# PEER decoder block: queue worked off in two more places, three lent slots, 16 carried expert steps

## The diff under test

`settle(0)` and `settle(1)` make TensorE run its queued expert steps, all or all but one, in the second trunk. Slots 5, 2 and 3 of `kv_space` join the ring from row 0 and leave it at rows 124, 124 and 198; ScalarE waits for their last row before it writes keys or values there, and the keys are laid out by block so that each block has a slot of its own. `CARRY` takes 16 expert steps from those laid before the third `choose` place of the second trunk and adds them to those laid after it.

```diff
--- before.py
+++ after.py
@@ -45,6 +45,7 @@
 ROWS = 17
 X_UNTIL = 283
 KV_FROM = 292
+EARLY_UNTIL = {5: 124, 2: 124, 3: 198}
 XKV_FROM = 500
 BANKS = 4
 TOKEN_BANK = 4
@@ -57,6 +58,7 @@
 PE_LAG = 8
 EARLY = 8
 FINAL_FROM = NBLK * PH - 2
+CARRY = 16
 LAG = 2
 SCRATCH = 1920
 EPS = 1e-6
@@ -193,6 +195,7 @@
 
     out = [(("row", k), 0, ALL_ROWS) for k in range(ROWS)]
     out += [(("x", b), 0, X_UNTIL) for b in GROUPS[-1]]
+    out += [(("unfilled", k), 0, until) for k, until in EARLY_UNTIL.items()]
     out += [(("kv", k), KV_FROM, ALL_ROWS) for k in range(6)]
     return out + [(("xkv", k), XKV_FROM, ALL_ROWS) for k in range(4)]
 
@@ -206,6 +209,7 @@
     line = [n for n, (_, first, _) in enumerate(spaces) if first == 0]
     for row in range(ALL_ROWS):
         line[0:0] = [n for n, (_, first, _) in enumerate(spaces) if first == row and row]
+        line = [n for n in line if spaces[n][2] > row]
         while spaces[line[0]][2] <= row:
             line.pop(0)
         n = line.pop(0)
@@ -269,8 +273,8 @@
             where = where + places[g + 1][:starts[g + 1]]
         else:
             heads = EARLY
-        total = heads * HEAD_STEPS
-        first = blocks[0] * PH * HEAD_STEPS
+        total = heads * HEAD_STEPS + (CARRY if g + 1 == len(GROUPS) else 0) - (CARRY if g + 2 == len(GROUPS) else 0)
+        first = blocks[0] * PH * HEAD_STEPS - (CARRY if g + 1 == len(GROUPS) else 0)
         whole, seen, done = sum(share for *_, share in where), 0.0, 0
         for gg, i, share in where:
             seen += share
@@ -341,7 +345,7 @@
         w_ring = sb("w_ring", [P, W_SLOTS, DC * CW])
         rows = sb("rows", [P, ROWS, D])
         kv_space = sb("kv_space", [P, 6, D])
-        k_mla = kv_space[0:QK, 0:4, :].rearrange("p a (b n) -> p (a b) n", n=SEQ)
+        k_mla = kv_space[0:QK, 0:4, :].rearrange("p a (h n) -> p a h n", n=P)
         v_mla = kv_space[:, 4:6, :].rearrange("p a (c h d) -> p (a c) h d", c=2, h=H)
         r_state = sb("r_state", [P, RH, RD])
         xkv_space = sb("xkv_space", [P, 4, D])
@@ -424,7 +428,7 @@
         best_c = sb("best_c", [P, TOPK], U32)
         split = sb("split", [P, 2, TOPK], U32)
 
-        spaces = {"row": rows, "x": h_sb, "kv": kv_space, "xkv": xkv_space}
+        spaces = {"row": rows, "x": h_sb, "kv": kv_space, "unfilled": kv_space, "xkv": xkv_space}
         ring = [spaces[name][:, k, :] for (name, k), *_ in row_spaces()]
 
         def const(name):
@@ -494,6 +498,13 @@
         def tile(*name):
             return tiles[name]
 
+        def used_at(row):
+
+            head, own = divmod(row, 2 * TOPK)
+            if own < TOPK or own - TOPK in DVE_PICKS[head]:
+                return dve_used, dve_done(head, own)
+            return pe_used, pe_done(head, own - TOPK)
+
         block = ctx.enter_context(nc.Block())
 
 
@@ -551,6 +562,12 @@
                 experts(later[:now])
                 del later[:now]
                 place[0] = place[0] + 1 if (g, place[0] + 1) in plan else 0
+
+            def settle(left):
+
+                now = max(0, len(later) - left)
+                experts(later[:now])
+                del later[:now]
 
             def turn_over(tl, src, n, rows_out=P):
 
@@ -638,6 +655,8 @@
             for g, blocks in enumerate(GROUPS):
 
                 left_operand("mix_t", blocks, normed, lambda b: norm_no[("mix", b)] + 1)
+                if g:
+                    settle(0)
                 for c in range(3):
                     rows_product(g, "in", c, CW if c < 2 else QR + KVR + ROPE - 2 * CW, blocks, "mp", "mix_t")
                     hook(g)
@@ -657,6 +676,8 @@
                     if g == 0 and j == 0:
                         for n in range(MEM_FIRST):
                             memory_product(n)
+                    if g and j:
+                        settle(1)
                     pe.wait_ge(lora_normed.sem, b + 1)
                     for i, n in ((0, 3), (1, 2)):
                         tl = open_tile(("lora_t", b, i))
@@ -696,7 +717,7 @@
                                 pe.wait_ge(*tile("k_t", b, h // 4).free)
                                 pe.wait_ge(*tile("q_t", b, h // 4).free)
                             tl = open_tile(("s", b, h))
-                            pe.matmul(tl.ap[:, 0:(b + 1) * P], q_t[0:QK, h, :], k_mla[:, h, 0:(b + 1) * P],
+                            pe.matmul(tl.ap[:, 0:(b + 1) * P], q_t[0:QK, h, :], k_mla[:, 0:b + 1, h, :],
                                       start=True, stop=False)
                             pe.matmul(tl.ap[:, b * P:(b + 1) * P], ident, const("causal"),
                                       start=False, stop=True).then_inc(tl.full[0], 1)
@@ -1036,6 +1057,8 @@
                         tl = tile("q", b, i)
                         act.wait_ge(*tl.full)
                         empty(tl, q_cat[:, 4 * i:4 * i + 4, :], tl.ap[:, 0:4 * QK].rearrange("p (c n) -> p c n", c=4))
+                    if b == GROUPS[-1][0]:
+                        act.wait_ge(*used_at(LAST_ROW[SPACE_NO[("unfilled", 5)]]))
                     for i in range(2):
                         tl = tile("kv", b, i)
                         kv = tl.ap[:, :].rearrange("p (c n) -> p c n", c=4)
@@ -1043,10 +1066,12 @@
                         link(nc.scalar.activation(k_cat[:, 4 * i:4 * i + 4, 0:NOPE], kv[:, :, 0:NOPE], ACT.Copy))
                         empty(tl, v_mla[:, b, 4 * i:4 * i + 4, :], kv[:, :, NOPE:NOPE + VD])
                     hook(g)
+                    if b in EARLY_UNTIL:
+                        act.wait_ge(*used_at(LAST_ROW[SPACE_NO[("unfilled", b)]]))
                     for i in range(2):
                         tl = tile("k_t", b, i)
                         act.wait_ge(*tl.full)
-                        empty(tl, k_mla[:, 4 * i:4 * i + 4, b * P:(b + 1) * P],
+                        empty(tl, k_mla[:, b, 4 * i:4 * i + 4, :],
                               tl.ap[0:QK, :].rearrange("p (c n) -> p c n", c=4))
                     for i in range(2):
                         tl = tile("q_t", b, i)
@@ -1556,12 +1581,7 @@
         @block.gpsimd
         def _(pool):
             def row_used(row):
-
-                head, own = divmod(row, 2 * TOPK)
-                if own < TOPK or own - TOPK in DVE_PICKS[head]:
-                    pool.wait_ge(dve_used, dve_done(head, own))
-                else:
-                    pool.wait_ge(pe_used, pe_done(head, own - TOPK))
+                pool.wait_ge(*used_at(row))
 
             def slot_free(head, row):
 
```

## What the kernel has to compute

```python
h = h + hybrid_mixer(rmsnorm(h, g_mix), ...)
h = h + memory_cross_attention(rmsnorm(h, g_xattn), ...)
h = h + peer_ffn(rmsnorm(h, g_ffn), w_pq, sub_keys, u_experts, v_experts)
return rmsnorm(h, g_final)

def peer_ffn(a, w_pq, sub_keys, u_experts, v_experts):
    q = (t @ w_pq).reshape(T, 8, 2, 128)
    s = einsum('thpd,pkd->thpk', q, sub_keys)
    top_s, top_i = top_k(s, 16)
    cand = top_s[:, :, 0, :, None] + top_s[:, :, 1, None, :]
    best_s, best_c = top_k(cand.reshape(T, 8, 256), 16)
    expert = i1 * 128 + i2            # of the chosen pairs
    gate = softmax(best_s)
    ...
    act = gelu(einsum('thkd,td->thk', u_experts[expert], t))
    return einsum('thk,thkd->td', gate * act, v_experts[expert])
```

## The kernel as it stood

| | before |
|---|---|
| median of 3 runs | 1853.48 us (1850.27 to 1854.13) |
| the profiled execution: time / span | 1855.09 us / 1853.3 us |
| DVE, PE, POOL, ACT busy | 1316.6, 1280.4, 1009.6, 395.8 us |
| DMA moved | 623.09 MB, mean 336 GB/s; 72.4% of the 16 engines' span is the gathers' queue |
| u row, dot product on DVE (L1262) | 374 in `rows`, mean 1218 ns |
| granted TensorE clock, mean | 0.849 |

### Its profile

One profiled execution on the slowest core, in us unless ns is written; L12 is line 12 of the kernel. 1 busy time (PEld: TensorE's weight loads), 2 busy tenths in 40 slices (PEclk: granted clock), 3 DMA queues, 4 the chain that ended last, 5 costly groups with the idle time before them and its releaser, 6 DMA issues. The chain is left out here.

```text
span 1853.3 us, 16613 instructions
## 1 busy us (share of the span) xinstructions
PE 1280.4 (69%) x4534; PEld 835.0 (45%) x4534; DVE 1316.6 (71%) x2758; ACT 395.8 (21%) x1013; POOL 1009.6 (54%) x1030
## 2 busy tenths in 40 slices
PE   7799899947857868788668696486666554344433
PEld 6588677734525434466446474243332221111111
DVE  1101322289998796678898887789789998977776
ACT  4422212211112433322212212111112210100201
POOL 0000000067672674777676765667767777777773
PEclk9899999979978979799889898787787777777777
DMA  6132322389996898999999999899999999999997
GB/s 212 58 137 93 135 93 89 117 346 420 386 401 223 311 396 322 407 417 420 420 421 419 421 420 421 341 375 419 420 368 408 404 403 408 420 420 420 420 420 301
DMA packets 166283, 623.09 MB, mean 336 GB/s; under 512 B 23216, under 2 KB 23472, under 8 KB 157232
## 3 DMA queue, kind: packets, MB, share of 16 engines
q0 software_dynamic: 147744, 537.99, 72.4%
q1 hardware_dynamic: 18448, 84.06, 12.1%
HBM read 619.88 MB, written 2.10 MB: 336 GB/s over the span
## 5 line engine op out<-in xcount | busy, mean ns | idle before, releaser
L1594 POOL DMA_INDIRECT rows<-in_u_experts,expert x374 | 377.9, 1010 | 544.3 <-DVE expert L1368 404.3
L529 PE MATMUL psum<-rows,diag 128*128 128x512 f32 x832 | 409.2, 641 | 224.8 <-ACT diag L948 155.8
L1262 DVE CUSTOM_DVE_ANT_0 rows<-rows,psum 128x1024 f32<-128x1024 f32 x374 | 439.7, 1218 | 18.6 <-DMA rows<-in_u_experts,expert 14.0
L1594 POOL DMA_INDIRECT rows<-in_v_experts,expert x368 | 353.5, 961 | 159.4 <-issue 89.1
L529 PEld LDWEIGHTS psum<-rows,diag 128*128 128x128 f32 x832 | 165.9, 206 | 436.3 <-issue 228.0
L607 PE MATMUL psum<-a_t,w_ring 128*128 128x256 f32 x768 | 174.3, 386 | 4.8 <-DVE a_t L1225 4.5
L1279 DVE SCALAR_TENSOR_TENSOR h_sb<-rows,pick_w,h_sb 128x1024 f32<-128x1024 f32 x121 | 155.6, 1286 | 22.7 <-DMA rows<-in_v_experts,expert 18.3
L607 PEld LDWEIGHTS psum<-a_t,w_ring 128*128 128x128 f32 x768 | 148.4, 194 | 31.1 <-issue 10.2
L593 PE MATMUL psum<-w_ring,a_t 128*128 128x256 f32 (+1 forms) x704 | 152.8, 378 | 1.9 <-DVE a_t L1225 1.6
L593 PEld LDWEIGHTS psum<-w_ring,a_t 128*128 128x128 f32 x704 | 132.6, 194 | 23.8 <-issue 6.7
L529 PE MATMUL psum<-kv_space,diag 128*128 128x512 f32 x180 | 95.8, 671 | 59.9 <-ACT diag L948 31.1
(11 more groups left out here) (167 smaller groups left out, 1636.1 us busy)
## 6 DMA issues: line engine op xcount, KB each, us to landing
w_ring<-in_w SPq DMA_DIRECT2D x70, 1024.0 KB, 6.9
rows<-in_u_experts,expert POOLq DMA_INDIRECT x374, 8.0
rows<-in_v_experts,expert POOLq DMA_INDIRECT x368, 8.6
w_ring<-in_w SPq DMA_DIRECT2D x4, 576.0 KB, 3.6
h_sb<-in_x SPq DMA_DIRECT2D x4, 512.0 KB, 5.9
out<-h_sb SPq DMA_DIRECT2D x4, 512.0 KB, 7.5
kv_space<-in_v_experts,expert POOLq DMA_INDIRECT x88, 8.9
kv_space<-in_u_experts,expert POOLq DMA_INDIRECT x86, 9.2
```

The costliest lines, as they stand in the source:

```text
L529: ins = pe.matmul(banks[SUM_BANK + i][:, :], diag[:, (turn_no - 1) % DIAGS, :], ring[s][:, i * 512:(i + 1) * 512], start=start, stop=stop)
L1262: nc.vector.tensor_tensor_reduce(out=ring[s], in0=ring[s], in1=t_psum, scale=1.0, scalar=0.0, op0=ALU.mult, op1=ALU.add, accum_out=dots[:, ...
L1594: nc.gpsimd.indirect_dma_start(ring[s], None, table[0], bass.IndirectOffsetOnAxis(ap=expert[:, head, k:k + 1], axis=0)).then_inc(row_in[s] ...
```

## Forecast, written ahead of the run

The prediction took the stream of expert rows to bound the kernel from about 380 us on. 1853.5 - 10 - 4 - 2 - 6 = 1831.5 us, with some given back at VectorE 1835 us, range 1817 to 1853.

## On the chip

Change in run time: +0.21%.

| | before | after |
|---|---|---|
| median of 20 runs each | 1854.02 us (1849.90 to 1861.60) | 1858.68 us (1853.57 to 1860.79) |
| ratio | | 1.0021, 95% interval 1.0012 to 1.0030 |
| span of the profiled execution | 1853.3 us | 1856.1 us |

What follows compares the result with a forecast made beforehand.

Steps and rivals of the forecast that it cites:

- first hole: Start of the second trunk, 570 to 620 us, stream at 193 GB/s: working off TensorE's queue gives back 10 us.
- second hole: 670 to 720 us, stream at 335 GB/s, GpSimd waiting for slots TensorE holds: 4 us of 10 won back.
- lent slots: Before row 198, three lent slots smooth the stream; two have gone by 570 to 620 us: 2 us gain.
- carried steps: At the second trunk's choice, 16 VectorE steps taken from before it shorten the 19.26 us list wait: 6 of 14 us.
- The stream of rows as what bounds the end: From about 380 us on, a microsecond won for the stream should reach the end, if VectorE keeps up.
- The other side: TensorE waits in settled places for rows in flight; the 19 us wait grows about 8 us: 1861 us; slower, chance 0.12.

## Review

### Why the prediction was wrong

Forecast were 1835 us and four gains: 10 us from the first hole, 4 from the second, 2 from the slots, 6 from the carried steps. The kernel came out about 4 us slower (ratio 1.0021). The main cause is the carried steps, expert steps moved from before the second trunk's choice to behind it: alone they cost 12.7 us (ratio 1.0061), where 6 us of gain were forecast, and they more than eat up the 10.2 us (0.9944) that the two settled places, where TensorE works off its queue, and the lent slots bring together.

**The stream of rows as what bounds the end: right only where slots are free.** It was said that a microsecond won for the stream reaches the end as long as VectorE keeps up. With the queue worked off and the slots but no carried steps, the lead of 13.6 us at row 288 did reach the end. With the carried steps the leads did not: 14.6 us at row 224 were 4.0 at row 288, and 17.2 us at row 544 were gone at row 640. The condition was read off one busy number. What has to keep up is VectorE and TensorE together, each working in order and each waiting for the other.

**The first hole, 10 us: no gain.** It was said that TensorE's queue of up to 8 rows, worked off at the start of the second trunk, gives back 8 x 1.24 us. This is TensorE's timeline there, before and then with the queue worked off (and the lent slots, no carried steps):

```profile
564.24 1.12 PE L558 MATMUL psum<-cst,mix 128*128 128x128 f32 x4 [18.29 <-DVE key_i L1339]
566.92 9.55 PE L593 MATMUL psum<-w_ring,a_t 128*128 128x256 f32 x32 [1.57 <-DVE a_t L1225]
576.31 1.88 PE L529 MATMUL psum<-h_sb,diag 128*128 128x512 f32 x4
578.03 3.60 PE L529 MATMUL psum<-rows,diag 128*128 128x512 f32 x8
581.46 7.07 PE L593 MATMUL psum<-w_ring,a_t 128*128 128x256 f32 x32
588.37 7.03 PE L529 MATMUL psum<-rows,diag 128*128 128x512 f32 x16
```

```profile
561.35 1.12 PE L575 MATMUL psum<-cst,mix 128*128 128x128 f32 x4 [18.27 <-DVE key_i L1364]
562.26 11.48 PE L540 MATMUL psum<-rows,diag 128*128 128x512 f32 x24
573.57 13.98 PE L610 MATMUL psum<-w_ring,a_t 128*128 128x256 f32 x64
587.38 1.88 PE L540 MATMUL psum<-rows,diag 128*128 128x512 f32 x4
589.10 4.51 PE L610 MATMUL psum<-w_ring,a_t 128*128 128x160 f32 x32
593.45 7.03 PE L540 MATMUL psum<-rows,diag 128*128 128x512 f32 x16
```

TensorE has been idle 18 us when the trunk begins. Four of these records on `diag` make one row. With the queue worked off it uses six waiting rows at once, in 11.48 us (three rows in the changed kernel, not 8); but the next place only fills the emptied queue again, so that two projections now come in one piece of 13.98 us, and the rows queued since stand behind that. The rows are 5.0 us ahead at row 128, before the hole, and 4.7 at row 160, after it; with the slots alone, and no queue worked off, they are 6.8 and 6.5 us ahead. GpSimd's waits for TensorE in 560 to 625 us fell only from 40.1 to 36.8 us. The longest wait moved from row 132 to row 141.

**The second hole, 4 us: mis-sized.** The same call before the second block's projections, with one step kept, took the wait at row 209 from 14.95 to 2.86 us and put the stream 17.2 us further ahead between rows 192 and 224; 6.9 of them were lost again by row 288. Here the queued rows are used right before the second block's projections, with no place in between that could fill the queue again. About 10 us are left to the end, so the sum for the queue, 14 us, was some 4 us too high and its two places were the wrong way round.

**The lent slots, 2 us:** alone they made no difference that can be measured (0.9991, 0.9973 to 1.0009); a gain of 2 us lies within that interval.

**The carried steps, 6 us of gain: the step that failed.** It was said that 16 steps x 1.22 us of VectorE's time, taken from before the choice, are about the 19.26 us that GpSimd waits for the first expert list, and that 6 us of them are kept. Three things in it were wrong.

The steps are not 16 passes of VectorE. With the carried steps alone VectorE does 253 dot products and 115 additions of rows before the list, in the kernel before 256 and 119. That is 3 x 1.22 + 4 x 1.29 = 8.8 us less; the other moved steps are TensorE's and one of weights.

The list did not come earlier: at 1163.27 us for 1163.87, and at 1152.20 for 1152.53 in the pair with the queue and the slots. In the kernel with the carried steps alone VectorE stands 9.00 us for TensorE's key scores before this list, where it stood 3.57 us before; no run isolates why the 8.8 us do not show. The wait of GpSimd shrank to 6.70 us because the rows came later to it. With the carried steps alone they go from 3.0 us ahead at row 224 to 14.6 us late at row 448, and in this stretch GpSimd waits 20.1 us for slots of TensorE, where it waited 2.7: fewer rows have been used at each place of the trunk, and slots come free later. The kernel with the queue and the slots but no carried steps is still 12.7 us ahead at row 448, so this loss belongs to the carried steps. It does not reach the end, as the wait for the list swallows it: row 512 starts 0.6 us earlier than before. So the shorter wait is no gain by itself. Only the second list, 11.8 us earlier, won 5.6 us by row 544.

The wait for the first list was not idle time of the kernel. While GpSimd stood still, VectorE and TensorE worked through the rows in the ring, and behind the choice GpSimd found the slots free. The kernel before has next to no slot waits from 1195 to 1345 us, and with VectorE's products halved there it gained nothing measurable (0.9991). With the queue and the slots but no carried steps this wait even grew, to 23.88 us, in a kernel that is 10 us faster. With the 16 steps carried over, 19 rows of the 27 slots are still unused when the list comes (3 rows of u, 5 of v on VectorE, 11 of v on TensorE), where the kernel before has 8, and from row 544 on the stream runs at the pace of the two engines that use them: 21.7 us are lost between rows 544 and 640. In the changed kernel the two longest slot waits there are these (timeline of GpSimd):

```profile
1278.60 0.94 POOL L1614 DMA_INDIRECT rows<-in_v_experts,expert  x1 [5.14 <-PE psum L540]
...
1316.75 0.94 POOL L1614 DMA_INDIRECT rows<-in_u_experts,expert  x1 [6.41 <-PE psum L540]
```

and this is what TensorE does around the end of the second of them:

```profile
1301.89 3.78 PE L540 MATMUL psum<-rows,diag 128*128 128x512 f32 x4 [16.79 <-ACT diag L969]
1305.46 8.31 PE L624 MATMUL psum<-a_t,w_ring 128*128 128x256 f32 x32
1313.61 0.61 PE L851 MATMUL psum<-sk,scratch 128*128 128x128 f32 x4
1314.06 15.62 PE L540 MATMUL psum<-rows,diag 128*128 128x512 f32 x36
```

It stands 16.79 us for a diagonal, then does a projection of 8.31 us and a score product, and only then the 36 records of nine rows in one run of 15.62 us, as the kernel holds up to 8 of its steps back in the queue. VectorE's next key scores stand behind such runs; it waits 16.5 us for them from 1195 to 1345 us. The Trainium skill, in "PSUM — Partial Sum Buffer", section "Engine vs sequencer instructions", states that matmuls start and complete in program order. The trace agrees: the slots of the nine rows come free only after the 8.31 us of a projection that has nothing to do with them.

That the work of the two engines is what takes the lead away behind the choice is shown: from row 544 to row 640 the changed kernel loses 21.5 us; with VectorE's products halved behind the choice it loses 2.2 us there and took 1842.94 us (0.9938), and with TensorE's additions halved it loses 7.9 us and took 1845.70 us (0.9932), where uncut its ratio is 1.0021. That it is the one engine alone is refuted by the same two runs. By which chain of waits the 11 further unused rows turn into 21 us is read from the trace, not shown by a run.

**The other side** was named as TensorE waiting in the settled places for rows in flight, 1861 us. The time was near by luck, the way was not: the two settled places and the slots together gained. The actual way, more unused rows in the ring behind the choice, was seen ("the moved rows keep 16 slots longer") and priced at less than it cost.

### What to carry to other kernels

A producer's wait for its input is a cost at a ring only if the consumers stand too. If they use the time to empty the ring, a fuller ring can turn the wait that was taken away into slot waits. When such a wait gets shorter, look whether what it waits for came earlier or the producer came later: here the list stood still and the rows were late. Before moving work across such a point, follow the same row numbers through both timelines and see where a lead is made and where it is spent. And when a change has several parts, run each alone: here two parts were worth 10 us and the third took them back.

### What the runs showed of the hardware

512 KB gathers, issued one by one, kept the DMA engines at 420 GB/s, one row in 1.24 us, with GpSimd busy 0.94 us for most of them (means by group 0.96 to 1.01 us). The Trainium skill, in "DMA: Bandwidth & Descriptors", section "Bandwidth", has 341 GB/s for a single transfer of 1 MB from GpSimd. The trace goes above it with transfers of half the size. In it six or seven are under way at once (8.0 to 8.6 us from issue to landing at 1.24 us apart); no run varied their number. Halving the columns of VectorE's dot product, 1,024 to 512, took it from 1217 to 685 ns. Halving the columns of the products of 88 rows on TensorE lowered its busy time from 1195 to 1345 us from 96.95 to 74.54 us.
